# Scores of 256 indexed tokens against 16384 experts: the tokens become the stationary operand, 512 expert columns move

## The chip, the cores and the metric

One Trainium2 chip, one of its cores. The program is one launch that computes a whole layer. The metric is the time of the launch on the device in microseconds (us).

## The reference, cut to what matters

The layer is a hybrid of linear attention and windowed attention, followed by a feed-forward part (PEER) with 16384 experts. All of it is float32. 512 prompt positions and 64 sample positions make 576 tokens of 2048 features. Only the feed-forward part is touched here:

```python
def block(xt):                                   # tokens x 2048
    q = (xt @ w_q).reshape(TB, PEER_HEADS, 2, PEER_HALF)
    s = jnp.einsum('thpd,hpnd->thpn', q, sub_keys)
    sv, si = lax.top_k(s, K)                     # 16 of 128 keys, twice
    ...                                          # 16 of the 256 pairs, idx = 8 heads x 16 experts
    gate = jax.nn.softmax(best, axis=-1)
    u_e = u[idx]
    v_e = v[idx]
    act = jax.nn.gelu(jnp.einsum('td,ted->te', xt, u_e), approximate=False)
    coef = gate * act
    return jnp.einsum('te,ted->td', coef, v_e)
```

The kernel does not fetch the `u` rows of each token. It forms the products of every token with every expert's `u` row (up products), takes gelu of them, and uses only those that the token picked.

## The kernel before

Stages follow one another with a barrier between them: norm and projection, attention, `merge_and_query` (output projection and the queries), `route`, `experts`, `finish`.

The 576 tokens are in two parts. The first 256 are the indexed tokens (`SPARSE = 256`, two tiles of 128). Their up products are made in `route`, gelu of them is stored in a DRAM scratch (`hot_scratch`), and in `experts` GpSimd (POOL) gathers for each token the values that it picked, one element per token and slot. The other 320 tokens are dense and are handled in `experts`.

The experts are numbered row by row: 128 rows of 128 experts. `c.d.u_t` holds `u` as [row, feature within a chunk (partition), 16 chunks, expert of the row]. One row is 1 MB, 8 KB to a partition.

`route` runs, for each of the 128 rows `m`, this pipeline:

- SyncE (SP) loads the row into one of three raw buffers (`first_raw`, `other_raw`, `rt_raw`) when the split of row `m - 3` is done.
- ScalarE (ACT) rounds each half of it (8 of the 16 chunks) to `u[HI]`, two buffers (`first_hi`, `other_hi`), L1478, when TensorE is done with that half of row `m - 2` (`dotted`).
- The rest `u[LO] = raw - u[HI]` is made by POOL for rows 2 to 67 (L1531) and by VectorE (DVE) for later rows (L1685).
- TensorE (PE) multiplies, L1733: 16 chunks, three products each (hi hi, hi lo, lo hi, `PASSES`), 48 matmuls in all, 128 expert columns stationary and 256 tokens moving, in float32r, into bank 5 or 6 by parity of the row.
- ACT takes gelu of the bank (128 x 256, L1485) and stores it to `hot_scratch` (L1489), with two buffers.

Beside this, rows 8 to 67 are five groups of 12 rows, one for each token tile. PE makes the key scores of the next tile (L1713), DVE picks the top 16 (L1564 to L1623) and PE turns the picks of dense tiles over (L1723). Rows 68 to 127 are five groups of 12 rows (`group_rows`); in the first eight rows of each there is also a step of the gate arrays of 8 tokens: POOL makes 8 one-hot tiles (L1540, two buffers), DVE makes the other factor (L1695), PE multiplies them (L1748, 8 matmuls of 128 x 128) and ACT copies them out (L1501). POOL begins a step when the arrays two steps before are done:

```python
pool.wait_ge(arrayed, n + 1)
for t in range(STEP):
    ... first[:, n % 2, t, :] ...
```

After the eighth step of a group SP stores 4 MB of gates (L1447). In program order ACT does in each row: gelu of the row, second half of row `m + 2`, the store, the array copy, first half of row `m + 3`. PE's program has a wait for the bank ahead of each row and a wait for the split ahead of each half.

The last lines of `merge_and_query` load the first two rows, and the stage `experts` begins with the first rows again for the 320 dense tokens; the loads that bring them are at the end of `route`.

Of the kernel before, what the change touches and what calls it, by code (L numbers as in the profile page):

```python
# [12 lines left out]
P = 128  # L13
# [342 lines left out]
def merge_and_query(nc, c, slots):  # L356

    ctx, sb, sem = stage(nc)
    with ctx:
# [995 lines left out]

def route(nc, c, raw, u):
# [3 lines left out]
    with ctx:  # L1360
# [25 lines left out]
        hot = sb("rt_hot", [P, 2, SPARSE])  # L1386
# [7 lines left out]
        raw_here, hot_stored = [[sem(f"rt_{x}{s}") for s in range(n)] for x, n in (("raw_here", 3), ("hot_stored", 2))]  # L1394
# [6 lines left out]
        halves = [slice(h * (KC // 2), (h + 1) * (KC // 2)) for h in range(2)]  # L1401
        stored_hot = sparse_hot(c).rearrange("(r e t) -> r e t", e=P, t=SPARSE)
# [24 lines left out]
        def _(sp):  # L1427
            def load(g, m, row):
                sp.sem_inc(c.held, 1)
                sp.dma_start(raw[m % 3][:, :, :], c.d.u_t[bass.ds(row, 1)].rearrange("a p k e -> (a p) k e")).then_inc(raw_here[m % 3], 16)  # L1430

            def row(g, m):
                sp.wait_ge(u_split_pool, m * 2 + 6)
                load(0, m + 3, m + 3)

            def group_row(g, m):
                j = m - LATE
                sp.wait_ge(u_split_dve, g * (2 * GROUP_ROWS) + (j * 2 + 6))
                if isinstance(g, int) and row_of(g, m) + 3 >= N_KEYS:
                    if row_of(g, m) + 3 < N_KEYS + FIRST_ROWS:  # L1440
                        load(g, m + 3, row_of(g, m) + 3 - N_KEYS)
                else:
                    load(g, m + 3, row_of(g, m) + 3)
# [8 lines left out]
            load(0, FIRST_ROWS, FIRST_ROWS)  # L1452
            rows(0, LATE, row)
            group_rows(sp, group_row)
            for s in range(2):
                sp.wait_ge(hot_stored[s], 8 * N_KEYS + 16)
# [3 lines left out]
        def _(act):  # L1460
# [13 lines left out]
            def u_hi(g, m, h):  # L1474
# [48 lines left out]
            group_rows(act, group_row)  # L1523

# [791 lines left out]
```

## Time and profile before

| | |
|---|---|
| time, median of 3 runs | 3973.15 us (3971.87 to 3973.25) |
| profiled execution, span from first to last instruction | 3969.7 us |
| PE busy in the span | 3681.4 us (93%) |
| DVE, ACT, POOL busy | 2548.7, 1268.9, 1846.2 us |
| up products of `route` (L1733), first to last start | 1255.2 to 2097.3 us of the span |
| instructions | 67705 |

The profile is one execution. Its span is 3.45 us below the median of the runs; no time of its own outside the span is given for it. A matmul's duration in a row is its latency; since matmuls are pipelined, the pace is read from the difference of starts.

### The profile page before, as it was taken

How to read it: one execution, taken by the hardware profiler on the slowest of the kernel's cores; microseconds unless marked ns; L12 is line 12 of the kernel's file. 1: busy time of each engine (PE TensorE's matmuls, PEld its weight loads, DVE VectorE, ACT ScalarE, POOL GpSimd, SP SyncE). 2: the span in 40 equal slices, each digit the busy share in tenths (PEclk: the TensorE clock that was granted, in tenths of full speed). 3: DMA queues.
4: the chain of work that ended last, by engine and by line, in shares of the span. 5: the costliest groups of instructions: out<-in, count | busy, mean ns of one | idle time of the engine just before them, and what ended most of it. 6: DMA issues, size and time to landing. Idle time of an engine off the chain costs nothing. (4 is left out here: it accounts for less than half of the span.)

```text
span 3969.7 us, 67705 instructions
## 1 busy us (share of the span) xinstructions
PE 3681.4 (93%) x26136; PEld 3596.4 (91%) x26136; DVE 2548.7 (64%) x3174; ACT 1268.9 (32%) x1334; POOL 1846.2 (47%) x1209
## 2 busy tenths in 40 slices
PE   6999957578998999999999999999999999999995
PEld 6999945458998999999999999999999999999995
DVE  5222145443555999444446888888887888888886
ACT  3111024312333444444443333333323332333322
POOL 1110133200102999988873555555554655455551
PEclk9999967668999999999999999999999999999998
DMA  4332111135554666555557888888888988888877
GB/s 167 112 113 107 32 57 34 53 90 196 175 171 162 202 204 203 192 208 199 207 219 271 312 309 312 308 312 307 308 315 291 331 304 317 309 308 301 320 289 249
DMA packets 257047, 880.71 MB, mean 222 GB/s; under 512 B 27279, under 2 KB 109839, under 8 KB 180064
## 3 DMA queue, kind: packets, MB, share of 16 engines
q1 hardware_dynamic: 187568, 572.01, 42.0%
q0 software_dynamic: 50208, 288.11, 18.6%
q10 hardware_dynamic: 19152, 18.96, 1.4%
q8 instruction: 79, 1.29, 0.1%
q14 instruction: 40, 0.33, 0.0%
HBM read 813.62 MB, written 65.31 MB: 221 GB/s over the span
## 5 line engine op out<-in xcount | busy, mean ns | idle before, releaser
L1866 POOL DMA_INDIRECT fetched<-in_v,at x256 | 521.0, 2035 | 627.5 <-DVE total L1983 573.8
L2051 PE MATMUL bank<-coef_hi,act_hi 128*128 128x320 f32 x2048 | 633.8, 309 | 10.7 <-DVE coef_lo L1970 6.1
L1983 DVE SCALAR_TENSOR_TENSOR total<-fetched,coef_s,total 128x2048 f32<-128x2048 f32 x256 | 600.6, 2346 | 65.5 <-issue 60.1
L2051 PE MATMUL bank<-coef_hi,act_lo 128*128 128x320 f32 x2048 | 632.5, 309 | 0.0
L2051 PE MATMUL bank<-coef_lo,act_hi 128*128 128x320 f32 x2048 | 632.5, 309 | 0.0
L1870 POOL DMA_INDIRECT hot_s<-hot_scratch,at x256 | 411.0, 1605 | 241.2 <-DVE coef_s L1976 164.8
L108 PE MATMUL bank<-act_hi,first_hi 128*128 128x320 f32 (+1 forms) x1408 | 432.8, 307 | 25.8 <-DVE first_lo L445 21.4
L108 PE MATMUL bank<-act_hi,other_hi 128*128 128x320 f32 (+1 forms) x1408 | 428.9, 305 | 4.1 <-DVE other_lo L445 4.1
L108 PE MATMUL bank<-act_lo,first_hi 128*128 128x320 f32 (+1 forms) x1408 | 431.9, 307 | 0.0
L108 PE MATMUL bank<-act_hi,first_lo 128*128 128x320 f32 (+1 forms) x1408 | 431.7, 307 | 0.0
L108 PE MATMUL bank<-act_lo,other_hi 128*128 128x320 f32 (+1 forms) x1408 | 428.2, 304 | 0.0
L108 PE MATMUL bank<-act_hi,other_lo 128*128 128x320 f32 (+1 forms) x1408 | 428.1, 304 | 0.0
L1918 ACT ACTIVATE hot<-bank 128x320 f32<-128x320 f32 x128 | 55.9, 437 | 1113.0 <-PE bank L108 1103.5
L2051 PEld LDWEIGHTS bank<-coef_hi,act_hi 128*128 128x128 f32 x2048 | 384.6, 188 | 11.9 <-DVE act_lo L1959 5.1
L1540 POOL TENSOR_SCALAR rt_first<-rt_number,picks_t 128x128 f32<-128x128 f32 x320 | 354.2, 1122 | 66.8 <-PE bank L1748 66.7
L2051 PEld LDWEIGHTS bank<-coef_lo,act_hi 128*128 128x128 f32 x2048 | 384.6, 188 | 0.0
L2051 PEld LDWEIGHTS bank<-coef_hi,act_lo 128*128 128x128 f32 x2048 | 384.5, 188 | 0.0
L1959 DVE TENSOR_TENSOR act_lo<-raw_v,act_hi 128x2048 fp32r<-128x2048 f32 x128 | 293.5, 2293 | 137.5 <-ACT act_hi L1914 137.5
L1733 PE MATMUL bank<-act_hi,first_hi 128*128 128x256 f32 x1024 | 290.3, 284 | 12.6 <-PEq L1755 9.7
L108 PEld LDWEIGHTS bank<-act_hi,first_hi 128*128 128x128 f32 x1408 | 267.6, 190 | 27.3 <-issue 12.0
L1733 PE MATMUL bank<-act_hi,other_hi 128*128 128x256 f32 x1024 | 288.1, 281 | 3.7 <-POOL other_lo L1531 3.7
L1733 PE MATMUL bank<-act_lo,first_hi 128*128 128x256 f32 x1024 | 287.2, 280 | 0.0
(373 smaller groups left out, 9199.3 us busy)
## 6 DMA issues: line engine op xcount, KB each, us to landing
raw_v<-in_v SPq DMA_DIRECT2D x128, 1024.0 KB, 6.7
first_raw<-in_u_t SPq DMA_DIRECT2D x107, 1024.0 KB, 5.1
other_raw<-in_u_t SPq DMA_DIRECT2D x106, 1024.0 KB, 5.5
rt_raw<-in_u_t SPq DMA_DIRECT2D x43, 1024.0 KB, 5.1
gates_scratch<-rt_space SPq DMA_DIRECT2D x5, 4096.0 KB, 12.2
gates<-gates_scratch SPq DMA_DIRECT2D x64, 320.0 KB, 7.4
space<-in_w_in SPq DMA_DIRECT2D x7, 2496.0 KB, 9.4
first_raw<-in_w_out SPq DMA_DIRECT2D x16, 1024.0 KB, 4.9
```

What stands on the lines that cost most here:

```text
L108: last = pe.matmul(out, stationary(a, k), moving(b, k), start=(k == 0 and n == 0), stop=(k == KC - 1 and n == len(PASSES) - 1))
L1540: last = pool.tensor_scalar(first[:, n % 2, t, :], number[:, :], c.picks_t[:, 0, at:at + 1], c.picks_t[:, 2, at:at + 1], ALU.is_equal, ALU ...
L1733: last = pe.matmul(c.bank[:, 5 + s, 0:SPARSE], u[a][s][:, k, :], c.act[b][:, k, 0:SPARSE], start=(k == 0 and n == 0), stop=(k == KC - 1 an ...
L1866: pool.indirect_dma_start(fetched[:, k % 2, :], None, c.d.v, bass.IndirectOffsetOnAxis(ap=at[:, s, k:k + 1], axis=0)).then_inc(fetched_her ...
L1870: pool.indirect_dma_start(hot_s[:, k:k + 1], None, row_elements, bass.IndirectOffsetOnAxis(ap=at[:, s, FETCH + k:FETCH + k + 1], axis=0)). ...
L1918: act.activation(hot[:, r, :], c.bank[:, r % 2, 0:DENSE], ACT.Gelu).then_inc(hot_ready, 1)
L1959: dve.tensor_tensor(v_slot(LO, s), raw_v[:, s].rearrange("e r (a d) -> e (r a) d", d=SPARSE), v_slot(HI, s).bitcast(F32), ALU.subtract).th ...
L1983: dve.scalar_tensor_tensor(out=total[:, :], in0=fetched[:, k % 2, :], scalar=coef_s[:, k:k + 1], in1=total[:, :], op0=ALU.mult, op1=ALU.ad ...
L2051: last = pe.matmul(c.bank[:, 4 + m, 0:DENSE], v_chunk(a, q % 2, r, m), coef[z][:, r, :], start=(r == 0 and n == 0), stop=(r == ROWS - 1 an ...
```

## The change

The roles of the operands of the up products are exchanged. A bundle of four expert rows (`U_ROWS`, 512 experts) is worked on together, in four steps. Step `q` of a bundle takes features of chunks `4q` to `4q + 3` of all four rows, so that one load is again 1 MB, now in pieces of 2 KB (four to a partition). PE loads 128 tokens of one chunk as the stationary operand and moves 512 expert columns, 4 pieces of 128; each of the two token tiles gathers its sums over the four steps in one full bank. So a step has 2 tiles x 4 chunks x 3 products = 24 matmuls of 512 columns. The halves of a step are two chunks each; in each half tile 0 comes first, then tile 1.

The banks 5, 6 and 7 are used in turn. ACT takes gelu of 128 x 512 twice in four steps: of tile 0 at the end of the bundle (as soon as its last product is done, semaphore `first_tile`), of tile 1 in the next step. There is one `hot` buffer, so each gelu waits until the store before it has landed. The last one uses `space` and is put after the last row, behind the wait for the last gates store. `hot_scratch` is now [token, expert], and the address of an element is `token * 16384 + expert` in place of `expert * 256 + token`.

```diff
--- before.py
+++ after.py
@@ merge_and_query, loads
-                    src = c.d.u_t[t - steps]
-                sp.dma_start(raw[t % 2][:, :, :], src).then_inc(raw_here[t % 2], 16)
+                    src = u_chunk(c, 0, t - steps)
+                dst = raw[t % 2][:, :, :] if t < steps else raw[t % 2].rearrange("p (r k) e -> p r k e", r=U_ROWS)
+                sp.dma_start(dst, src).then_inc(raw_here[t % 2], 16)
...
+U_ROWS = 4
+U_COLS = U_ROWS * P
+EXPERTS = N_KEYS * P
+
+def u_chunk(c, group, quarter):
+    return c.d.u_t[bass.ds(group * U_ROWS, U_ROWS), :, 4 * quarter:4 * quarter + 4, :].rearrange("r p k e -> p r k e")
...
+        def by_row(buffer):
+            return buffer.rearrange("p (r k) e -> p r k e", r=U_ROWS)
+
+        def half_of(buffer, h):
+            return by_row(buffer)[:, :, 2 * h:2 * h + 2, :]
+
+        def group_at(g, m):
+            return g * (GROUP_ROWS // U_ROWS) + m // U_ROWS
+
+        def sums_at(g, m, tile):
+            return group_at(g, m) * SPARSE_TILES + tile
+
+        def sums_bank(m, tile):
+            return c.bank[:, 5 + (m // U_ROWS * SPARSE_TILES + tile) % 3, 0:U_COLS]
...
@@ ScalarE
-                act.activation(u[HI][m % 2][:, halves[h], :], raw[m % 3][:, halves[h], :], ACT.Copy).then_inc(u_rounded, 1)
+                act.activation(half_of(u[HI][m % 2], h), half_of(raw[m % 3], h), ACT.Copy).then_inc(u_rounded, 1)
+            def hot_of(g, m, tile, dst):
+                act.wait_ge(hot_stored, sums_at(g, m, tile) * 16 + 16)
+                if tile == 0:
+                    act.wait_ge(first_tile, group_at(g, m) + 1)
+                else:
+                    act.wait_ge(dotted, row_of(g, m) * 2 + 6)
+                act.sem_inc(c.held, 1)
+                act.activation(dst, sums_bank(m, tile), ACT.Gelu).then_inc(hot_ready, 1)
+
+            def store_hot(g, m, tile, src):
+                act.wait_ge(hot_ready, sums_at(g, m, tile) + 4)
+                act.sem_inc(c.held, 1)
+                act.dma_start(stored_hot[tile * P:(tile + 1) * P, bass.ds(group_at(g, m) * U_COLS, U_COLS)], src).then_inc(hot_stored, 16)
             def row(g, m, arrays=False):
-                s = m % 2
-                act.wait_ge(hot_stored[s], row_of(g, m) * 8 + 8 * (2 - s))
+                ends, begins = m % U_ROWS == U_ROWS - 1, m % U_ROWS == 0 and m > 0
+                if ends:
+                    hot_of(g, m, 0, hot[:, :])
+                if begins:
+                    hot_of(g, m - 1, 1, hot[:, :])
                 act.wait_ge(dotted, row_of(g, m) * 2 + 6)
-                act.sem_inc(c.held, 1)
-                act.activation(hot[:, s, :], c.bank[:, 5 + s, 0:SPARSE], ACT.Gelu).then_inc(hot_ready, 1)
                 u_hi(g, m + 2, 1)
-                act.wait_ge(hot_ready, row_of(g, m) + 3)
-                act.sem_inc(c.held, 1)
-                act.dma_start(stored_hot[bass.ds(row_of(g, m), 1)].rearrange("a e t -> (a e) t"), hot[:, s, :]).then_inc(hot_stored[s], 16)
+                if ends:
+                    store_hot(g, m, 0, hot[:, :])
+                if begins:
+                    store_hot(g, m - 1, 1, hot[:, :])
...
             group_rows(act, group_row)
+            act.wait_ge(gates_stored, 16 * GROUPS + 16)
+            hot_of(GROUPS - 1, LATE + GROUP_ROWS - 1, 1, space[:, 0:U_COLS])
+            store_hot(GROUPS - 1, LATE + GROUP_ROWS - 1, 1, space[:, 0:U_COLS])
@@ GpSimd and VectorE: the same subtraction on half_of(...) in place of halves[h]
@@ VectorE, addresses
-                dve.scalar_tensor_tensor(out=expert[:, 1, :], in0=expert[:, 0, :], scalar=float(SPARSE),
+                dve.scalar_tensor_tensor(out=expert[:, 1, :], in0=expert[:, 0, :], scalar=1.0,
...
-            dve.tensor_tensor(own[:, :], c.ident[:, :], number[:, :], ALU.mult).then_inc(token_ready, 1)
+            dve.scalar_tensor_tensor(out=own[:, :], in0=c.ident[:, :], scalar=float(EXPERTS), in1=number[:, :],
+                                     op0=ALU.mult, op1=ALU.mult).then_inc(token_ready, 1)
@@ TensorE
             def dots(g, m, split, done):
-                s = m % 2
-                pe.wait_ge(hot_ready, row_of(g, m) + 1)
+                quarter = m % U_ROWS
                 for h in range(2):
                     pe.wait_ge(split, g * (2 * GROUP_ROWS) + ((m - done) * 2 + h + 5))
-                    for k in range(KC)[halves[h]]:
-                        for n, (a, b) in enumerate(PASSES):
-                            last = pe.matmul(c.bank[:, 5 + s, 0:SPARSE], u[a][s][:, k, :], c.act[b][:, k, 0:SPARSE],
-                                             start=(k == 0 and n == 0), stop=(k == KC - 1 and n == len(PASSES) - 1))
+                    begins, ends = quarter == 0 and h == 0, quarter == U_ROWS - 1 and h == 1
+                    for tile in range(SPARSE_TILES):
+                        if begins:
+                            pe.wait_ge(hot_ready, sums_at(g, m, tile) + 1)
+                        for k in range(2 * h, 2 * h + 2):
+                            for n, (a, b) in enumerate(PASSES):
+                                last = pe.matmul(sums_bank(m, tile), c.act[a][:, 4 * quarter + k, tile * P:(tile + 1) * P],
+                                                 by_row(u[b][m % 2])[:, :, k, :],
+                                                 start=(begins and k == 0 and n == 0), stop=(ends and k == 3 and n == len(PASSES) - 1))
+                        if ends and tile == 0:
+                            last.then_inc(first_tile, 1)
                     last.then_inc(dotted, 1)
```

## Rows read from the trace of the kernel before

**Rows 1.** The page: busy time of the engines, share of the span, instructions.

```profile
PE 3681.4 (93%) x26136; PEld 3596.4 (91%) x26136; DVE 2548.7 (64%) x3174; ACT 1268.9 (32%) x1334; POOL 1846.2 (47%) x1209
```

**Rows 2.** Stretches of `route`: us, then busy time of PE, PEld, DVE, ACT, POOL.

```profile
1300.00:1370.00 70.00, 69.28 (x602) 68.81 (x601) 69.34 (x230) 34.23 (x41) 65.69 (x25) 1.00 0.62 204
...
1950.00:2050.00 100.00, 93.95 (x798) 92.91 (x797) 44.95 (x37) 41.54 (x50) 84.65 (x76) 1.00 0.56 202
```

**Rows 3.** Waits within `route`: us in total, times, longest.

```profile
POOL rt_first L1540 <- PE bank L1748: 66.7, 5, 16.9
...
PE bank L1748 <- issue: 20.1, 21, 1.4
...
PE bank L1733 <- POOL other_lo L1531: 3.7, 4, 1.4
```

**Rows 4.** PE in order of time: 256 columns, 34 matmuls in a row, first and last.

```profile
1500.00 0.28 PE L1733 MATMUL bank<-act_hi,other_hi 128*128 128x256 f32 x1
...
1503.89 0.28 PE L1733 MATMUL bank<-act_hi,other_hi 128*128 128x256 f32 x1
```

**Rows 5.** PE in order of time: 288 columns, 22 in a row, first and last.

```profile
1230.12 0.29 PE L108 MATMUL bank<-act_hi,other_hi 128*128 128x288 f32 x1
...
1232.92 0.29 PE L108 MATMUL bank<-act_hi,first_hi 128*128 128x288 f32 x1
```

**Rows 6.** PE in order of time: 320 columns, 21 in a row, first and last.

```profile
2399.98 0.31 PE L2051 MATMUL bank<-coef_lo,act_hi 128*128 128x320 f32 x1
...
2402.92 0.31 PE L108 MATMUL bank<-act_hi,other_hi 128*128 128x320 f32 x1
```

**Rows 7.** PE in order of time after a wait: 14 starts in a row, first and last.

```profile
1662.08 0.41 PE L1733 MATMUL bank<-act_hi,first_lo 128*128 128x256 f32 x1
...
1664.85 0.35 PE L1733 MATMUL bank<-act_hi,first_hi 128*128 128x256 f32 x1
```

**Rows 8.** POOL in order of time, two rows of the first tile group.

```profile
1311.58 7.54 POOL L1531 TENSOR_TENSOR first_lo<-other_raw,first_hi 128x1024 fp32r<-128x1024 f32 x2 [2.35 <-ACT first_hi L1478]
1319.08 8.86 POOL L1531 TENSOR_TENSOR other_lo<-rt_raw,other_hi 128x1024 fp32r<-128x1024 f32 x2
```

**Rows 9.** Gate arrays of the last group, and the array before: PE in order of time.

```profile
1986.00 1.95 PE L1748 MATMUL bank<-rt_first,query_t 128*128 128x128 f32 x16
2016.05 1.95 PE L1748 MATMUL bank<-rt_first,query_t 128*128 128x128 f32 x16
2023.49 1.95 PE L1748 MATMUL bank<-rt_first,query_t 128*128 128x128 f32 x16
...
2073.05 1.95 PE L1748 MATMUL bank<-rt_first,query_t 128*128 128x128 f32 x16
```

**Rows 10.** POOL in order of time, same group: the six steps after the first array.

```profile
2018.10 54.42 POOL L1540 TENSOR_SCALAR rt_first<-rt_number,picks_t 128x128 f32<-128x128 f32 x48 [15.35 <-PE bank L1748]
```

**Rows 11.** Groups by line, ACT: a function over 512 columns of a bank.

```profile
L883 ACT ACTIVATE prompt_ebd<-bank 128x512 f32<-128x512 f32 x4 | 2.4, 603 | 0.0
```

**Rows 12.** POOL copies of 256 columns, in two pieces and in one.

```profile
L855 POOL COPY space<-space 128x256 f32<-128x256 f32 x4 | 1.6, 401 | 0.0
L854 POOL COPY prompt_k_t<-prompt_k_t 128x256 f32<-128x256 f32 x4 | 1.6, 401 | 0.0
```

**Rows 13.** The page, issues: KB each, median us to landing.

```profile
raw_v<-in_v SPq DMA_DIRECT2D x128, 1024.0 KB, 6.7
first_raw<-in_u_t SPq DMA_DIRECT2D x107, 1024.0 KB, 5.1
```

**Rows 14.** Line L1489, 1300 to 1650 us: stores of gelu, issue to landing.

```profile
DMA to landing us min/median/max: 1.7/3.4/5.8
```

**Rows 15.** The end of `route`, and the first load of `experts`.

```profile
2097.73 0.39 ACT L1485 ACTIVATE rt_hot<-bank 128x256 f32<-128x256 f32 x1 [1.34 <-PE bank L1733]
...
2098.23 0.34 ACTq L1489 DMA_DIRECT2D hot_scratch<-rt_hot  x1
...
2101.39 0.33 SPq L1810 DMA_DIRECT2D first_raw<-in_u_t  x1
```

More of the change, by code:

```diff
@@ L1385, in route @@
         total = sb("rt_total", [P, 2, PHEADS])
-        hot = sb("rt_hot", [P, 2, SPARSE])
+        hot = sb("rt_hot", [P, U_COLS])
         raw = raw + [sb("rt_raw", [P, KC, P])]
@@ L1393, in route @@
         keyed = sem("rt_keyed")
-        raw_here, hot_stored = [[sem(f"rt_{x}{s}") for s in range(n)] for x, n in (("raw_here", 3), ("hot_stored", 2))]
+        raw_here = [sem(f"rt_raw_here{s}") for s in range(3)]
+        hot_stored, first_tile = sem("rt_hot_stored"), sem("rt_first_tile")
         u_rounded, u_split_pool, u_split_dve, dotted, hot_ready = (
@@ L1400, in route @@
         four = [P, PHEADS, TOPK, TOPK]
-        halves = [slice(h * (KC // 2), (h + 1) * (KC // 2)) for h in range(2)]
-        stored_hot = sparse_hot(c).rearrange("(r e t) -> r e t", e=P, t=SPARSE)
+        stored_hot = sparse_hot(c).rearrange("(t e) -> t e", e=EXPERTS)
+        def by_row(buffer):
[8 more added lines that the diff above has]
+            return c.bank[:, 5 + (m // U_ROWS * SPARSE_TILES + tile) % 3, 0:U_COLS]
         def rows(begin, end, row):
@@ L1427, in _, with load, load_row @@
         def _(sp):
-            def load(g, m, row):
+            def load(g, m):
                 sp.sem_inc(c.held, 1)
-                sp.dma_start(raw[m % 3][:, :, :], c.d.u_t[bass.ds(row, 1)].rearrange("a p k e -> (a p) k e")).then_inc(raw_here[m % 3], 16)
+                sp.dma_start(by_row(raw[m % 3]), u_chunk(c, group_at(g, m), m % U_ROWS)).then_inc(raw_here[m % 3], 16)
+            def load_row(m, n):
+                sp.sem_inc(c.held, 1)
+                sp.dma_start(raw[m % 3][:, :, :], c.d.u_t[n]).then_inc(raw_here[m % 3], 16)
             def row(g, m):
                 sp.wait_ge(u_split_pool, m * 2 + 6)
-                load(0, m + 3, m + 3)
+                load(0, m + 3)
             def group_row(g, m):
@@ L1440, in group_row @@
                     if row_of(g, m) + 3 < N_KEYS + FIRST_ROWS:
-                        load(g, m + 3, row_of(g, m) + 3 - N_KEYS)
+                        load_row(m + 3, row_of(g, m) + 3 - N_KEYS)
                 else:
-                    load(g, m + 3, row_of(g, m) + 3)
+                    load(g, m + 3)
                 if j == GROUP_STEPS:
@@ L1451, in _ @@
             sp.dma_start(number[:, :], c.d.number).then_inc(const_here, 16)
-            load(0, FIRST_ROWS, FIRST_ROWS)
+            load(0, FIRST_ROWS)
             rows(0, LATE, row)
             group_rows(sp, group_row)
-            for s in range(2):
-                sp.wait_ge(hot_stored[s], 8 * N_KEYS + 16)
+            sp.wait_ge(hot_stored, 16 * (N_KEYS // U_ROWS * SPARSE_TILES) + 16)
             sp.wait_ge(gates_stored, 16 * GROUPS + 16)
@@ L1529, in u_lo @@
                     pool.wait_ge(u_rounded, m * 2 + (h + 1))
-                    at = slice(None), halves[h], slice(None)
-                    pool.tensor_tensor(u[LO][m % 2][at], raw[m % 3][at], u[HI][m % 2][at].bitcast(F32), ALU.subtract).then_inc(u_split_pool, 1)
+                    pool.tensor_tensor(half_of(u[LO][m % 2], h), half_of(raw[m % 3], h), half_of(u[HI][m % 2], h).bitcast(F32),
+                                       ALU.subtract).then_inc(u_split_pool, 1)
             rows(FIRST_ROWS, LATE, u_lo)
@@ L1653, in _ @@
             dve.sem_inc(gates_stored, 16)
-            for s in range(2):
-                dve.sem_inc(hot_stored[s], 16)
+            dve.sem_inc(hot_stored, 16)
             dve.wait_ge(const_here, 48)
-            dve.tensor_tensor(own[:, :], c.ident[:, :], number[:, :], ALU.mult).then_inc(token_ready, 1)
+            dve.scalar_tensor_tensor(out=own[:, :], in0=c.ident[:, :], scalar=float(EXPERTS), in1=number[:, :],
+                                     op0=ALU.mult, op1=ALU.mult).then_inc(token_ready, 1)
             dve.wait_ge(token_ready, 1)
@@ L1660, in _ @@
             dve.wait_ge(token_ready, 2)
-            dve.tensor_scalar(token[:, 1:2], token[:, 0:1], float(P), None, ALU.add).then_inc(token_ready, 1)
+            dve.tensor_scalar(token[:, 1:2], token[:, 0:1], float(P * EXPERTS), None, ALU.add).then_inc(token_ready, 1)
             dve.wait_ge(token_ready, 3)
@@ L1683, in u_lo @@
                     dve.sem_inc(c.held, 1)
-                    at = slice(None), halves[h], slice(None)
-                    dve.tensor_tensor(u[LO][m % 2][at], raw[m % 3][at], u[HI][m % 2][at].bitcast(F32), ALU.subtract).then_inc(u_split_dve, 1)
+                    dve.tensor_tensor(half_of(u[LO][m % 2], h), half_of(raw[m % 3], h), half_of(u[HI][m % 2], h).bitcast(F32),
+                                      ALU.subtract).then_inc(u_split_dve, 1)
             wide = [P, STEP, N_KEYS]
@@ L1754, in _ @@
             pe.sem_inc(dotted, 4)
-            pe.sem_inc(hot_ready, 2)
+            pe.sem_inc(hot_ready, 3)
             rows(0, 1, row)
```

## The prediction

> **What bounds the kernel now.** I read the page first: PE is busy for 93% of the span [rows 1], so the kernel ends earlier only if PE gets through its program faster or waits less. The 6144 matmuls of L1733 run from 1255 to 2097 us, so `route` is the stage to read, and I cut it into stretches. In the part with the token tiles PE is busy for 69.28 of 70 us, DVE for 69.34 and POOL for 65.69: three engines near their limit. In the part with the gate arrays PE has 93.95 of 100 and POOL 84.65 [rows 2]. The waits say who is late [rows 3]. In the tile part PE waits for POOL's split four times, 3.7 us together. In the array part it waits 21 times, 20.1 us, for something that the profile does not name, ahead of L1748.
>
> That second wait can be named from the order of time. From the first array of a group to its eighth it takes 57.0 us (2016.05 to 2073.05); at PE's own pace, 7.44 us from array to array where nothing is late, seven of them would take 52.1 [rows 9]. POOL starts its third step when the first array is done and needs 54.42 us for six steps without a pause [rows 10]. So from the first to the eighth array POOL sets the pace, seven rows of each group. From the eighth array to the next first it is 30.05 us, five rows and one array at PE's pace, and POOL waits (66.7 us in five times [rows 3]). PE sets the pace in 68 rows before the groups and in five rows for each of five groups (for the last, the four at its end and one at its head): 93 of 128. A faster PE is worth something only there.
>
> In the tile part POOL gives way when DVE runs wide operations: two rows of it take 16.40 us [rows 8] where PE takes 11.3, and there PE runs into it, by up to 1.4 us. Such a burst comes once in each of five tiles and covers some three rows, so about 15 of the 93 give nothing back. POOL's 65.69 of 70 us also says that the part can't become more than some 4.3 us in 70 shorter.
>
> **PE's rate, the term that decides.** Before, a row is 48 matmuls of 256 columns; after, a step is 24 of 512. The columns are the same, 12288. What changes is what a matmul costs beyond its columns.
>
> The 34 starts of 256 columns are 3.89 us over 33 intervals, 117.9 ns each [rows 4]. 288 columns: 2.80 over 21, 133.3 ns [rows 5]. 320 columns: 2.94 over 20, 147.0 ns [rows 6]. At 2.4 GHz the columns alone are 106.7, 120.0 and 133.3 ns, so the excess is 11.2, 13.3 and 13.7 ns. No row has 512 columns in this type. Two readings:
>
> - *The excess belongs to the columns.* Per column it is 0.4604, 0.4630 and 0.4594 ns, equal to 0.8%. Then 512 columns take 235.7 ns and the step is 5.66 us, the 5.66 of now (48 x 117.9). Nothing is gained.
> - *The excess belongs to the instruction and its weight load.* Then 512 columns take 213.3 + 13.7 = 227.0 ns and the step is 5.45 us, 0.21 less.
>
> For the first: the excess grows from 256 to 320 as the columns do, and it is gone at the 1.2 GHz level, where 13 intervals take 2.77 us, 213.1 ns each, exactly the columns [rows 7]; a fixed cost would rather stay. For the second: from 288 to 320 it hardly grows. A constant for all three misses by 1.3 ns to either side, a constant rate by 0.6. I take the first; the second is a rival. The bounds for a matmul are 213.3 ns (no excess, as at the low level) and 237.1 ns (the rate of 288 columns).
>
> The Trainium skill (TensorE: Matmul & The Clock Gate, Back-to-back issue gap) has a fixed cost per matmul, N/2.4 + 2.5 ns, in the warm state. For 256 columns that would be 109.2 ns, and this trace has 117.9, so the rule does not hold as it stands for these matmuls. By it 512 columns would be an estimated 215.8 ns, the step 5.18 us, and the kernel some 35 us faster, 3938 us.
>
> **The other edits.**
>
> *Rounding and splitting in pieces.* ACT, DVE and POOL do the same 1024 elements a half, now in four pieces of 256. POOL copies 256 columns in two pieces in 401 ns and in one piece in 401 [rows 12]. I take nothing. As an upper bound, at 5% on POOL the bursts would grow by 0.8 us each, 4 us in all.
>
> *Gelu.* 128 of 0.39 us [rows 15] become 64 of about 0.60 [rows 11]; ACT has half of its time free, so the 12 us that it saves are not on the path. It moves: before, a matmul group could not reuse its bank before the gelu of two rows back, now it has three banks and four rows. Nothing is late there.
>
> *One hot buffer.* Tile 1's gelu waits for the landing of tile 0's store, and behind it in ACT's queue are the second half of the rounding for the row after next and the array copy. The store goes out about 0.3 us after the end of a bundle, and lands 1.7 to 5.8 us after issue, 3.4 in the median [rows 14]; the gelu's turn is at about 3.9 us, and its successor is not due before 5.7. The median fits; the longest makes the successor about 1 us late. The split that hangs on it is needed a row and a half after its release, of which ACT and POOL use some 3.9 of 8.5 us, so it is hidden outside the bursts. I take 0; bound 2 us in each of five bursts, 10 us.
>
> *Loads of 2 KB pieces.* The nearest row is `raw_v`, also 1 MB in 2 KB pieces: 6.7 us to landing against 5.1 [rows 13], in a busier stage. A load has two rows from its issue, 11 us. Hidden; without that cover it would be at most 1.6 us a row.
>
> *The end of `route`.* Here nothing covers. PE's last product frees ACT at 2097.73; the store of gelu went out at 2098.23, and the next stage's first load is at 2101.39 [rows 15]. After: the tile 0 store goes out at about 2098.0, lands 1.7 us later at the earliest [rows 14], and only then comes the gelu of tile 1 (0.6), 0.2 to its store, 1.7 to its landing: 2102.2 in place of 2099.9. I take +2.4 us; bounds +1 (another engine's last split holds the barrier now) and +6 (both stores take the median 3.4).
>
> *The rest.* Address scale and gather: same instructions, same number of elements. Nothing.
>
> **Sum.** 128 steps at unchanged pace, 0; end +2.4. On the profiled span 3969.7 + 2.4 = 3972.1. The median is 3.45 us above that span, so 3975.5 us.
>
> **Rivals.**
>
> *A fixed cost per matmul (faster).* 0.21 us less in 93 - 15 = 78 rows is 16.4 us; in the other 50 POOL gives the time back as PE's wait. With the end, -14.0: 3959 us. With no excess at all the step is 5.12 us; POOL's limit then caps the tile part, and about 37 us go: 3936. It passes the bound of 0.2% from 5.5 ns saved per 512 columns. For it speaks the flat step from 288 to 320, against it the rate and the low clock. 0.37.
>
> *The pieces of the moving operand cost (slower).* The new operand is four pieces of 128 columns; all matmuls of this size now stream one piece. If a quarter of the 11.2 ns goes to each of three further pieces, a matmul is 8.4 ns longer, the step 0.20 us, 93 rows 18.8: 3994 us. If each whole 11.2 did, 4050. It decides from 2.5 ns per matmul. No row speaks for it; other engines stream pieces at no cost. 0.10.
>
> *The single hot buffer holds ACT (slower).* The 10 us of above: 3985 us. The median landing speaks against it. 0.05.
>
> **How the numbers follow.** Forecast 0.48, with its own range 3970 to 3981. 0.2% is 7.9 us, which is about what a measurement tells from no change. Faster is the first rival, 0.37; slower the other two less the part of them that stays under the bound, 0.13; the rest is same, 0.50. The range 3948 to 3989 takes in the forecast, the fixed cost from 13.7 ns down to about 8, and the held ACT; it leaves out the skill's rule and the dear pieces, together under 0.2.
>
> **What the profile after would show.** Starts of the 512 columns 235 to 237 ns apart in a run without waits; 227 says fixed cost, over 239 says pieces. From the first to the eighth array still 57 us, and 30.0 from the eighth to the first (29.0 with the fixed cost). PE's waits for POOL's split still a few us, more if the step is shorter. From PE's last product of `route` to the first load of `experts` 6.0 us in place of 3.7. Wrong is the forecast above all if the first of these is not as said.

## The result, and the profile after

The changed kernel takes 3966.7 us in the median of 20 runs (3961.5 to 3972.8); the kernel before takes 3972.7 us in 20 runs beside it (3969.3 to 3977.0). The ratio is 0.9985, with a 95% interval of 0.9978 to 0.9991: 3.6 to 8.7 us faster. The forecast was 3975.5 us, 2.8 us slower. The interval excludes no change, so the sign of the forecast was wrong. A later set of runs of the same kernel gave 0.9987 (0.9978 to 0.9996).

The page of the changed kernel answers to [rows 1]. PE's busy time is the same, with 3072 matmuls fewer. POOL is busy for 19.5 us less, and 11.0 of them are in one group, L1588 (L1540 before), its operation on 128 columns: 320 of them take 1086 ns in the mean, and 1122 before. No edit touches it.

```profile
PE 3682.5 (93%) x23064; PEld 3452.5 (87%) x23064; DVE 2552.0 (64%) x3174; ACT 1268.2 (32%) x1270; POOL 1826.7 (46%) x1209
...
L1588 POOL TENSOR_SCALAR rt_first<-rt_number,picks_t 128x128 f32<-128x128 f32 x320 | 343.2, 1086 | 67.8 <-PE bank L1802 67.7
```

PE in order of time answers to [rows 4]: the first and the last of 18 matmuls of 512 columns, 3.97 us over 17 intervals, 233.5 ns each.

```profile
1499.86 0.39 PE L1784 MATMUL bank<-first_hi,act_hi 128*128 128x512 f32 x1
...
1503.83 0.40 PE L1784 MATMUL bank<-other_hi,act_lo 128*128 128x512 f32 x1
```

The next view answers to [rows 9]: the eight gate arrays of the third group, PE in order of time.

```profile
1837.58 1.95 PE L1802 MATMUL bank<-rt_first,query_t 128*128 128x128 f32 x16
1844.97 1.95 PE L1802 MATMUL bank<-rt_first,query_t 128*128 128x128 f32 x16
1852.36 1.95 PE L1802 MATMUL bank<-rt_first,query_t 128*128 128x128 f32 x16
1860.43 2.02 PE L1802 MATMUL bank<-rt_first,query_t 128*128 128x128 f32 x16 [0.52 <-issue]
1868.57 2.02 PE L1802 MATMUL bank<-rt_first,query_t 128*128 128x128 f32 x16 [0.51 <-issue]
1876.71 2.02 PE L1802 MATMUL bank<-rt_first,query_t 128*128 128x128 f32 x16 [0.51 <-issue]
1884.85 2.02 PE L1802 MATMUL bank<-rt_first,query_t 128*128 128x128 f32 x16 [0.51 <-issue]
1892.32 1.95 PE L1802 MATMUL bank<-rt_first,query_t 128*128 128x128 f32 x16
```

Here lies the gain. From the first to the eighth it is 54.74 us, where this group took 56.96 before. Two intervals are 7.39 us, PE's own pace. Four end in a wait of 0.5 us (8.07, 8.14, 8.14, 8.14), and the last is 7.47. In the third group before, the same intervals were 7.44, 7.44, 8.10, 8.95, 8.84, 8.17 and 8.02. The last group, the one of [rows 9], gains less: it takes 56.20 us in place of 57.0, and two of its intervals are still 8.92.

The stages, from the start times in the profiled executions (us):

| | before | after |
|---|---|---|
| first product of `route` to first array | 413.6 | 412.0 |
| first array to last array | 404.2 | 394.4 |
| last array to first product of `experts` | 28.9 | 31.2 |
| from there to the end | 1867.7 | 1871.9 |

The last line is no effect of the change that I can show: over all kernels below it goes from 1867.4 to 1874.5, for those with 256 columns (1867.7 to 1872.4) as for those with 512.

### The profile page after: what moved, and what is told of

The parts are those of the page before. It is cut to its first block and busy times, and to the rows that moved or that the text cites. A ratio compares the mean times of both kernels' runs of the same rounds, so it can differ in the third digit from the quotient of the medians.

```text
span 3966.0 us, 61268 instructions
## 1 busy us (share of the span) xinstructions
PE 3682.5 (93%) x23064; PEld 3452.5 (87%) x23064; DVE 2552.0 (64%) x3174; ACT 1268.2 (32%) x1270; POOL 1826.7 (46%) x1209
## 5 line engine op out<-in xcount | busy, mean ns | idle before, releaser
L1924 POOL DMA_INDIRECT hot_s<-hot_scratch,at x256 | 399.8, 1562 | 243.5 <-DVE coef_s L2030 167.1
L1588 POOL TENSOR_SCALAR rt_first<-rt_number,picks_t 128x128 f32<-128x128 f32 x320 | 343.2, 1086 | 67.8 <-PE bank L1802 67.7
L108 PEld LDWEIGHTS bank<-act_hi,other_hi 128*128 128x128 f32 x1408 | 264.0, 188 | 5.3 <-DVE other_lo L446 5.2
L108 PEld LDWEIGHTS bank<-act_lo,first_hi 128*128 128x128 f32 x1408 | 267.7, 190 | 0.0
L108 PEld LDWEIGHTS bank<-act_hi,first_lo 128*128 128x128 f32 x1408 | 267.7, 190 | 0.0
```

What stands on the lines that cost most here:

```text
L108: last = pe.matmul(out, stationary(a, k), moving(b, k), start=(k == 0 and n == 0), stop=(k == KC - 1 and n == len(PASSES) - 1))
L1588: last = pool.tensor_scalar(first[:, n % 2, t, :], number[:, :], c.picks_t[:, 0, at:at + 1], c.picks_t[:, 2, at:at + 1], ALU.is_equal, ALU ...
L1924: pool.indirect_dma_start(hot_s[:, k:k + 1], None, row_elements, bass.IndirectOffsetOnAxis(ap=at[:, s, FETCH + k:FETCH + k + 1], axis=0)). ...
```

## What makes POOL faster: three reasons

The edits leave POOL's work in the array part alone. These reasons remained: the gelu, which no longer stands ahead of ScalarE's rounding in each row (the phase of VectorE against POOL); the splits in four pieces; and PE's step, 0.05 us shorter (5.60 us in place of 5.65 from start to start). I looked at one interval that waits for POOL, the fourth of the second group. Before, in order of time (ACT, DVE, then one POOL instruction):

```profile
1777.88 0.38 ACT L1485 ACTIVATE rt_hot<-bank 128x256 f32<-128x256 f32 x1 [1.76 <-PE bank L1733]
1778.16 1.05 ACT L1478 ACTIVATE other_hi<-other_raw 128x1024 fp32r<-128x1024 f32 x1
...
1779.35 1.23 DVE L1685 TENSOR_TENSOR other_lo<-other_raw,other_hi 128x1024 fp32r<-128x1024 f32 x1 [1.87 <-ACT other_hi L1478]
1780.51 1.23 DVE L1695 TENSOR_TENSOR query_t<-rt_number,picks_t 128x1024 f32<-128x1024 f32 x1
...
1779.68 2.64 POOL L1540 TENSOR_SCALAR rt_first<-rt_number,picks_t 128x128 f32<-128x128 f32 x1
```

The same interval after; the first POOL row holds two instructions, of which the first, undisturbed, is 0.79 us.

```profile
1775.55 1.06 ACT L1507 ACTIVATE other_hi<-other_raw 128x1024 fp32r<-128x1024 f32 x1 [0.87 <-PE bank L1784]
...
1776.75 1.30 DVE L1732 TENSOR_TENSOR other_lo<-other_raw,other_hi 128x1024 fp32r<-128x1024 f32 x1 [1.64 <-ACT other_hi L1507]
1778.14 1.30 DVE L1743 TENSOR_TENSOR query_t<-rt_number,picks_t 128x1024 f32<-128x1024 f32 x1
...
1776.54 2.18 POOL L1588 TENSOR_SCALAR rt_first<-rt_number,picks_t 128x128 f32<-128x128 f32 x2
1778.70 1.41 POOL L1588 TENSOR_SCALAR rt_first<-rt_number,picks_t 128x128 f32<-128x128 f32 x1
```

A POOL instruction that starts while a VectorE operation runs ends some 0.6 us after that operation. After, the second of the two starts at 1777.31, within the split, which ends at 1778.05; it ends at 1778.72. The next starts at 1778.70, within the factor, which ends at 1779.44; it ends at 1780.11. Before, POOL's instruction starts at 1779.68, within the split (to 1780.58), and the factor (from 1780.51) follows without a gap, so that it is held over both, to 1782.32. It takes 2.64 us and loses 1.85 against an undisturbed one. After, a gap of 0.09 us lets one through in between: two lose 0.62 each, 1.24 together. The third VectorE operation of a row costs POOL 0.91 before and 0.71 after, since POOL's instruction meets it later. Together that is 0.8 us a row: 8.95 and 8.15.

By the Trainium skill (SBUF — State Buffer, Who interferes with whom) a VectorE instruction with two SBUF inputs contends with a GpSimd instruction that reads SBUF, the ports that the two share are an exclusive lock, and the order of issue decides who is blocked. For POOL the rows agree: the instruction that POOL had begun before the split took its 0.79 us, and the one that began within it waited for its end. For VectorE they don't. The split of before starts at 1779.35, within a POOL instruction that runs to 1779.69, and takes 1.23 us, as it does with POOL idle; in the array part of that kernel the operations that start 0.3 to 0.7 us into a POOL instruction take 1.22 to 1.23 us, and those that start 0.1 to 0.3 us into one up to 1.42; the longest of all is 1.53. So VectorE loses 0.3 us at most, and POOL bears the rest.

The waits show the sum of it, answering to [rows 3]: PE's wait ahead of the arrays was 20.1 us in 21 times, and is 8.2 us shorter.

```profile
POOL rt_first L1588 <- PE bank L1802: 67.7, 5, 16.7
...
PE bank L1802 <- issue: 11.9, 20, 1.3
```

## The experiments

**PE's rate by itself.** A stage was added between the merged weights and `route`, with trains of 48 matmuls:

```diff
+            run(512, w[:, 0, 0:P], flat[:, 0:512])
+            for n in (128, 192, 256, 320, 384, 448, 512):
+                run(n, w[:, 0, 0:P], flat[:, 0:n])
+            run(512, w[:, 0, 0:P], x.rearrange("p (r k) e -> p r k e", r=4)[:, :, 1, :])
+            run(256, x[:, 0, :], w[:, 1, 0:256])
+            run(512, x[:, 0, :], w[:, 1, 0:512])
```

> The kernel before with a stage of its own between the merged weights and the route: trains of 48 matmuls, one [128x128] f32r weight each, with a moving operand of 512 columns (a warm-up), then 128, 192, 256, 320, 384, 448 and 512 contiguous columns, then 512 columns taken as four pieces of 128, then 256 and 512 columns of the activations under an up chunk. Theory of the prediction (the excess over columns at 2.4 GHz belongs to the columns): the pitch is about 1.10 to 1.15 times N/2.4, 512 columns take 233 to 236 ns, 128 about 59 ns. Rival (a fixed cost of 11 to 14 ns for each matmul): 512 columns take about 227 ns, 128 about 66 ns. Pieces of the moving operand: if they cost, the four-piece train is slower than the contiguous one of 512; the changed kernel's pitch of 233.4 ns says that they do not. The rest of the kernel is as before; its total is longer by the trains, about 100 us.

The total of the one run was 4068.9 us, 94.5 us longer, by the trains. The granted clock was 1.00 in all of them. PE in order of time, middle stretches of seven trains; the interval is the time less one matmul, over the count less one:

```profile
1265.77 4.40 PE L1361 MATMUL bank<-first_hi,act_hi 128*128 128x128 f32 x38
1276.80 4.47 PE L1361 MATMUL bank<-first_hi,act_hi 128*128 128x256 f32 x38
1281.70 6.47 PE L1361 MATMUL bank<-first_hi,act_hi 128*128 128x320 f32 x43
1288.77 7.41 PE L1361 MATMUL bank<-first_hi,act_hi 128*128 128x384 f32 x41
1297.28 9.05 PE L1361 MATMUL bank<-first_hi,act_hi 128*128 128x448 f32 x44
1307.71 9.49 PE L1361 MATMUL bank<-first_hi,act_hi 128*128 128x512 f32 x40
1318.21 10.43 PE L1361 MATMUL bank<-first_hi,act_hi 128*128 128x512 f32 x44
```

Mean intervals of the last 30 of each train: 111.6 ns for 128 and for 192 columns, 113.3 for 256, 146.7 for 320, 176.7 for 384, 202.2 for 448, 233.3 for 512, and 233.3 again for 512 in four pieces. With an up chunk stationary, as before the change, 256 columns take 117.8 and 512 take 228.9 ns. So with the tokens stationary, as after the change, the reading that the prediction took is right from 320 columns on (0.451 to 0.460 ns a column), the pieces of the moving operand cost nothing, and 227 ns are not reached. The other two trains show that the change does two things to the pace which the prediction took for one: the wider operand alone would save 6.7 ns for every 512 columns (228.9 in place of 2 x 117.8), and the exchange of the operands gives 4.4 of them back (233.3 in place of 228.9). Why the exchange costs that, no run shows. What I expected of 128 columns (59 ns) is wrong: under 256 columns the interval stops falling at 111.6 ns.

**The splits in pieces alone.** The kernel before, with the new halves for rounding and splitting:

```diff
-    pool.tensor_tensor(u[LO][m % 2][at], raw[m % 3][at], ...)
+    pool.tensor_tensor(half_of(u[LO][m % 2], h), half_of(raw[m % 3], h), ...)
```

(the same on ACT and DVE, and PE takes the features in that order)

> The kernel before, with rounding and splitting in the new halves (four pieces of 256 elements in place of 1024 contiguous ones), and the matmuls of a row in that order of features; everything else as before, 256 columns moving and a gelu in every row. If the four-piece access is what made POOL's and DVE's steps shorter, the array rows that wait for POOL fall from 8.95 to 8.15 us, first to eighth array from 57.0 to 54.8 us, and the time is 9 us shorter (3964). If only the place of the gelu matters, or the matmuls' own rate, it is as before within 2 us (3971 to 3974).

3975.9 us against 3974.4, ratio 1.0002 (0.9993 to 1.0011). From the first to the eighth array 57.31, 55.54, 57.14, 57.12 and 57.23 us. The pieces are not the reason.

**The gelu behind the rounding, in the kernel before.**

```diff
+                act.wait_ge(dotted, row_of(g, m) * 2 + 6)
+                u_hi(g, m + 2, 1)
                 act.wait_ge(hot_stored[s], row_of(g, m) * 8 + 8 * (2 - s))
-                act.wait_ge(dotted, row_of(g, m) * 2 + 6)
                 act.sem_inc(c.held, 1)
                 act.activation(hot[:, s, :], c.bank[:, 5 + s, 0:SPARSE], ACT.Gelu).then_inc(hot_ready, 1)
-                u_hi(g, m + 2, 1)
```

> The kernel before, with ScalarE's rounding of a row's second half put ahead of the gelu in place of behind it; nothing else. Theory now (phase): with the gelu of 0.38 us ahead of it, the rounding, and with it VectorE's second split, comes so late that the split and the factor of the arrays run back to back and hold one POOL instruction over both; without it they hold two shorter ones, and a row that waits for POOL has one POOL instruction less of delay. Then the array rows fall from 8.95 to about 8.15 us, first to eighth array from 57.0 to about 54.8 us, and the time is 8 to 10 us shorter (about 3964). Rival (the shorter time comes from the pieces, or from TensorE's shorter step of 5.60 in place of 5.64 us): unchanged within 2 us. Third: the order sets the gelu back and holds nothing, so there is no loss on any theory.

3968.7 us against 3974.4, ratio 0.9981 (0.9972 to 0.9990), 4.0 to 11.1 us faster with these moved lines alone. Its arrays of the third group, first, fourth to eighth:

```profile
1840.33 1.95 PE L1748 MATMUL bank<-rt_first,query_t 128*128 128x128 f32 x16
...
1863.32 2.02 PE L1748 MATMUL bank<-rt_first,query_t 128*128 128x128 f32 x16 [0.51 <-issue]
1871.49 2.02 PE L1748 MATMUL bank<-rt_first,query_t 128*128 128x128 f32 x16 [0.49 <-issue]
1879.56 2.02 PE L1748 MATMUL bank<-rt_first,query_t 128*128 128x128 f32 x16 [0.60 <-issue]
1887.73 2.02 PE L1748 MATMUL bank<-rt_first,query_t 128*128 128x128 f32 x16 [0.50 <-issue]
1895.04 1.95 PE L1748 MATMUL bank<-rt_first,query_t 128*128 128x128 f32 x16
```

54.71 us, rows of 8.07 to 8.17, with 256 columns and a PE step as before. The last group again gains less: 56.13 us, with two rows of 8.93 and 8.94. The array part is 395.5 us (404.2 before), 8.7 us shorter. In the interval looked at above, VectorE's split still follows the start of the rounding by 1.2 us, but both come 0.25 us earlier than in the kernel before; a gap of 0.1 us opens between split and factor, and the POOL instruction there takes 1.40 us in place of 2.64:

```profile
1779.10 1.29 DVE L1685 TENSOR_TENSOR other_lo<-other_raw,other_hi 128x1024 fp32r<-128x1024 f32 x1 [1.65 <-ACT other_hi L1478]
1780.49 1.30 DVE L1695 TENSOR_TENSOR query_t<-rt_number,picks_t 128x1024 f32<-128x1024 f32 x1
...
1779.66 1.40 POOL L1540 TENSOR_SCALAR rt_first<-rt_number,picks_t 128x128 f32<-128x128 f32 x1
```

**The delay put back into the changed kernel**, in two sizes. First:

```diff
                 act.wait_ge(dotted, row_of(g, m) * 2 + 6)
+                if not ends and not begins:
+                    act.wait_ge(token_ready, 3)
+                    act.activation(own[:, 160 * (m % 2):160 * (m % 2) + 160], c.act[HI][:, 0, 0:160].bitcast(F32), ACT.Copy)
                 u_hi(g, m + 2, 1)
```

> The changed kernel, with a dummy operation of ScalarE (160 columns, about 0.3 us) ahead of the rounding of the second half in the rows that have no gelu there: the delay that the gelu gave before. It is work added, and no result is used. Theory now (phase): the array rows that wait for POOL go back from 8.15 to about 8.95 us, first to eighth array from 54.8 to about 57 us, and the time is 7 to 10 us longer than the changed kernel's, about 3974. Rival (the pieces or TensorE's step shortened them): it stays at 3965 to 3967, as the rounding is waited for by nothing else on the path.

3968.0 us, ratio 0.9985 (0.9976 to 0.9994): as the changed kernel. My number was missed. The groups take 55.57, 54.79, 54.80, 54.76 and 57.08 us; in the last three rows take 8.93, in the first one takes 8.86. In the rows that had the idle operation the rounding came only 0.09 us later (the operation starts 0.16 us earlier than the rounding had, and each costs 0.25), and two rows in four had none. So the dose was doubled:

```diff
+                if arrays:
+                    act.activation(c.bank[:, 4, 256 * (m % 2):256 * (m % 2) + 256], c.act[HI][:, 0, 0:256].bitcast(F32), ACT.Copy)
                 u_hi(g, m + 2, 1)
```

> The changed kernel with an idle operation of ScalarE (256 columns into a free bank, about 0.38 us) ahead of the rounding of the second half in every row that has an array. It is work added, and no result is used. The one before it (160 columns) moved the rounding by 0.09 us only, as the operation starts 0.15 us before the rounding would, and it left out two rows in four; this one moves it by about 0.2 us, as the gelu did in the kernel before, in all. Theory (the place of VectorE's split against its factor): the two come to overlap by a few hundredths again and hold one POOL instruction over both, the rows that wait for POOL go from 8.15 to 8.95 us, first to eighth array from 54.8 to about 57 us, and the time is 8 to 11 us longer than the changed kernel's (3975 to 3978). Rival (the matmuls' shorter step, 5.60 for 5.64 us, decides): rows stay at 8.15 us and the time at 3966 to 3968.

3973.6 us against 3975.6 of the kernel before, ratio 0.9997 (0.9988 to 1.0006); the changed kernel's is 0.9985 (0.9978 to 0.9991), so some 5 us went. The two intervals overlap, and the trace decides. Arrays of the third group, first, fourth to eighth:

```profile
1838.82 1.95 PE L1804 MATMUL bank<-rt_first,query_t 128*128 128x128 f32 x16
...
1861.68 2.02 PE L1804 MATMUL bank<-rt_first,query_t 128*128 128x128 f32 x16 [0.52 <-issue]
1870.60 2.02 PE L1804 MATMUL bank<-rt_first,query_t 128*128 128x128 f32 x16 [1.30 <-issue]
1878.74 2.02 PE L1804 MATMUL bank<-rt_first,query_t 128*128 128x128 f32 x16 [0.51 <-issue]
1887.65 2.02 PE L1804 MATMUL bank<-rt_first,query_t 128*128 128x128 f32 x16 [1.29 <-issue]
1895.12 1.95 PE L1804 MATMUL bank<-rt_first,query_t 128*128 128x128 f32 x16
```

Every second row is back at 8.92 us, in the last group all three: 56.3 us in four groups and 57.0 in the last, and the array part is 401.3 us, 6.9 longer than in the changed kernel. In the interval looked at above, the fourth of the second group and again 8.91 us, split and factor stand end to end (1776.63 and 1777.87, 1.23 us each), and the POOL instruction there takes 2.56 us. So the place of ScalarE's rounding gives and takes these microseconds. Against PE's last product of the half, the edit to the kernel before had brought it forward by 0.21 us; the doubled dose sets it back by 0.16, the first one by 0.08. The pace between (8.14) in every second row I had not expected. There a POOL instruction starts 0.13 us ahead of the factor and takes its 0.79 us undisturbed; in the kernel before, in the same place, it starts 0.06 us ahead of it and is held, 1.83 us. The lead alone doesn't settle it, though: of the POOL instructions of all profiles here that start 0.11 to 0.14 us ahead of such a VectorE operation, 11 of 47 are held.

**POOL out of the way, in both kernels.** Four buffers of the first one-hot operand, two of them in a part of `query_t` that is free by then:

```diff
-                pool.wait_ge(arrayed, n + 1)
+                if n == 2:
+                    pool.wait_ge(query_ready, TILES)
+                pool.wait_ge(arrayed, max(n - 1, 1))
...
-                    last = pool.tensor_scalar(first[:, n % 2, t, :], ...
+                    last = pool.tensor_scalar(firsts[n % 4][:, t, :], ...
...
```

(PE reads `firsts[j % 4]` in the same way.) In the kernel before:

> The kernel before with four buffers of the first one-hot operand in place of two, so that POOL works up to four arrays ahead; nothing else. Theory (POOL's pace sets the third to sixth row of a group, and nothing else does): all seven intervals between the arrays of a group are 7.4 us (a row of 5.64 and an array of 1.8), first to eighth array 52.1 in place of 56.4 to 57.1 us, and over five groups 22 to 25 us are gained: 3949 to 3952. If POOL has no time to work ahead (it needs 8 x 8.95 = 71.6 of 82 us in a group, so it should), the gain is less, and arrays late in the groups still wait. Rival (the rows are slowed by VectorE or by the port that POOL and VectorE share, and POOL's wait only shows it): the intervals stay above 8 us, and the gain is under 5 us.

In the changed kernel:

> The changed kernel with four buffers of the first one-hot operand. If the gain of the change over the kernel before came from POOL's shorter rows (8.15 for 8.95 us), it must vanish here, where POOL is hidden in both: this kernel and the one before with four buffers are then within 3 us (the change keeps 0.04 us in each of 128 rows, 5 us at most, and loses 2.4 at the end of the route). First to eighth array 51.7 us (7.39 each) in place of 54.8, gain over the changed kernel 14 to 17 us: 3949 to 3952. Rival (the gain is the matmuls' own): 7 to 9 us faster than the kernel before with four buffers, about 3942.

3953.6 and 3951.2 us on one chip, where the kernel before has 3975.6; ratios 0.9949 (0.9935 to 0.9962) and 0.9939 (0.9925 to 0.9952). The first and the eighth array of the third group, in the kernel before with four buffers:

```profile
1835.32 1.95 PE L1753 MATMUL bank<-rt_first,query_t 128*128 128x128 f32 x16
...
1887.40 1.95 PE L1753 MATMUL bank<-query_t 128*128 128x128 f32 x16
```

and in the changed one:

```profile
1831.32 1.95 PE L1807 MATMUL bank<-rt_first,query_t 128*128 128x128 f32 x16
...
1883.05 1.95 PE L1807 MATMUL bank<-query_t 128*128 128x128 f32 x16
```

52.08 and 51.73 us: seven rows at PE's pace, 7.44 and 7.39. So in four groups it was POOL alone that held the rows. The first group has 57.7 and 55.5 us: POOL comes to it straight from the token tiles and has no lead. With POOL hidden the array parts are 386.2 and 381.6 us, 4.6 apart in place of 9.8. Of the 4.6, 2.2 are in the first group, where POOL is not hidden, and the rest is PE's own pace. So in the trace POOL's part of the gain is gone where POOL is hidden. The times alone don't show it: they differ by 2.4 us, and five runs each can tell that neither from nothing nor from 6.

**The end of `route` alone**, in the changed kernel: for the last row, the first tile's store and the second tile's gelu go ahead of the last rounding. The gelu is written to `space`, as in the changed kernel, but no longer waits for the landing of the first tile's store.

```diff
+                at_end = isinstance(g, int) and row_of(g, m) == N_KEYS - 1
+                if at_end:
+                    store_hot(g, m, 0, hot[:, :])
+                    act.wait_ge(gates_stored, 16 * GROUPS + 16)
                 act.wait_ge(dotted, row_of(g, m) * 2 + 6)
+                if at_end:
+                    act.activation(space[:, 0:U_COLS], sums_bank(m, 1), ACT.Gelu).then_inc(hot_ready, 1)
+                    store_hot(g, m, 1, space[:, 0:U_COLS])
                 u_hi(g, m + 2, 1)
...
             group_rows(act, group_row)
-            act.wait_ge(gates_stored, 16 * GROUPS + 16)
-            hot_of(GROUPS - 1, LATE + GROUP_ROWS - 1, 1, space[:, 0:U_COLS])
-            store_hot(GROUPS - 1, LATE + GROUP_ROWS - 1, 1, space[:, 0:U_COLS])
```

> The changed kernel, with the last gelu of the second tile written into the free part of the arrays' buffer ahead of the last rounding, so that it doesn't wait for the first tile's store to leave the one hot buffer. Theory: ScalarE reaches the first load of the expert stage 3.7 us instead of 6.1 us after the last product, the time from the last array to the first product of the experts falls from 31.2 to about 29 us, and the whole is 2 to 2.5 us shorter than the changed kernel (3964). Rival (the load's own 5 us to landing and the rounding behind it set the start whatever ScalarE does): unchanged within 0.5 us.

3965.5 us, ratio 0.9977 (0.9968 to 0.9986). Against the changed kernel's 0.9985 this cannot be told from nothing; the trace can. ScalarE at the end, and the first load of `experts`; the changed kernel:

```profile
2087.38 1.06 ACT L1507 ACTIVATE other_hi<-first_raw 128x1024 fp32r<-128x1024 f32 x1 [0.82 <-PE bank L1784]
2087.48 0.34 ACTq L1521 DMA_DIRECT2D hot_scratch<-rt_hot  x1
2089.59 0.60 ACT L1516 ACTIVATE rt_space<-bank 128x512 f32<-128x512 f32 x1 [1.15 <-DMA hot_scratch<-rt_hot]
2090.29 0.34 ACTq L1521 DMA_DIRECT2D hot_scratch<-rt_space  x1
...
2093.48 0.33 SPq L1864 DMA_DIRECT2D first_raw<-in_u_t  x1
```

and with the edit:

```profile
2084.34 0.60 ACT L1535 ACTIVATE rt_space<-bank 128x512 f32<-128x512 f32 x1 [0.64 <-PE bank L1788]
2085.03 0.34 ACTq L1521 DMA_DIRECT2D hot_scratch<-rt_space  x1
2085.52 1.06 ACT L1507 ACTIVATE other_hi<-first_raw 128x1024 fp32r<-128x1024 f32 x1 [0.59 <-ACT rt_space L1535]
...
2088.91 0.33 SPq L1868 DMA_DIRECT2D first_raw<-in_u_t  x1
```

From the operation that PE's last product releases to the load it is 4.6 us in place of 6.1 (3.7 before [rows 15]), and from the last array to the first product of `experts` 29.6 in place of 31.2. 1.6 us came back, not 2.3: the rounding now starts 1.2 us after that product, and VectorE's split behind it ends 1.0 us before the load.

**Both together, and the changed kernel again.**

> The changed kernel with both: four buffers of the first one-hot operand, and the last gelu into the arrays' buffer. If the two gains lie in different stretches (groups of arrays; end of the route), they add up: 14 to 17 us from the first and 2 to 2.5 us from the second, 3947 to 3950 us, and first to eighth array 51.7 us in four groups. Rival (the rows now end earlier and the store or the load of the end of the route collides with something else): no more than the four buffers alone, 3951.

> The changed kernel itself, on the chip of the run before it, to put the kernels that were derived from it beside it. It should come out 5 to 8 us under the kernel before again (3966 to 3969), with rows that wait for POOL of 8.15 us in four groups; the last group, where one or two rows took 8.92 us, may differ from execution to execution on the theory that a few hundredths of a microsecond decide which of two paces a row takes.

3951.5 us (0.9945, 0.9931 to 0.9958) and 3966.8 us (0.9987, 0.9978 to 0.9996). In the trace both savings are there (array part 380.9 us, end of `route` 29.6), but the time is not below that of the four buffers alone, which ran on another chip: 1.6 us is less than the jitter of the rest. The changed kernel's array part was 395.2 us (394.4 in the first profile), its groups 55.56, 54.78, 54.75, 54.74 and 56.19 us, once more with the fast pace in the three in the middle. Against both kernels of the comparison the four buffers are the better version, with or without the other edit.

## Why the prediction was wrong, step by step

- *POOL's pace in the array part, "still 57 us".* This step failed, and it holds most of the miss. I took POOL's rate as given, since no edit touched POOL's array work. The rate depends on where VectorE's three operations of a row fall, and that on ScalarE, whose gelu the change moves. I had priced the moved gelu at nothing ("nothing is late there"), as ACT had half its time free; its 0.2 us of delay was on nobody's path and decided the phase. The array part fell by 9.8 us. The first two intervals, at PE's pace, give 0.10 us in each of five groups, and the four stretches from eighth to first array 1.1 us together, 1.6 in all; the other 8.2 are POOL's, as much as PE's wait ahead of the arrays fell (20.1 to 11.9). The moved gelu alone took 8.7 us from the array part of the kernel before.
- *"Seven rows of each group".* Wrong too. Each group's first two intervals are 7.44 us, since POOL has filled two buffers ahead; [rows 9] showed that with 2016.05 and 2023.49, and I read the sum only.
- *PE's rate.* Right in mechanism only in part, and off in size. The predicted interval was 235.7 ns; it is 233.4, the sum of two effects (wider operand, exchanged operands) of which the prediction saw one. The 117.9 ns of before, read over 33 intervals, are 117.8 in the rows without a wait. So a step takes 5.60 us in place of 5.65. It was summed as 0, and is 0.05 us in each row at PE's pace: 1.6 us in the array part, and 1.6 us less were found in the token tiles, where the second profile of the changed kernel is another 2.7 us lower (409.3 us), so that this part is only of that size.
- *A fixed cost per matmul* (227.0 ns, 3959 us) and *pieces of the moving operand* (3994 us): the pieces cost nothing, by the trains of matmuls, and the changed step keeps no fixed cost of that size (233.4 ns, not 227.0). The part of the excess that the wider operand does save, 6.7 ns, the exchange of the operands mostly takes back. The time came out between the forecast and the first of these rivals for another reason, so that 3966.7 lies in the stated range 3948 to 3989 by luck; it is outside the forecast's own 3970 to 3981.
- *Rounding and splitting in pieces, 0.* Right: 1.0002.
- *One hot buffer, 0.* The gelu does wait for the store, nine times, 7.8 us in all and 2.1 the longest, and no product is late for it. PE's waits for POOL's split of `other_lo` stay four, 4.2 us in place of 3.7 [rows 3].
- *The end of `route`, +2.4.* Right: 6.1 us in place of 3.7, and 31.2 in place of 28.9 from the last array.

The parts worked out here, 8.2 and 3.2 us less and 2.3 more, make 9.1 us less; the runs say 3.6 to 8.7. The rest is in stages that the change doesn't touch and that differ by more from execution to execution. What stays open is why the last group keeps rows of 8.92 us, two of them in both profiles of the changed kernel (in one of these split and factor stand end to end again, 2030.37 and 2031.58, and a POOL instruction takes 2.47 us), why the first group has one of 8.85 in the second profile alone, and how POOL's starts come to lie on one side of VectorE's or the other: I could read it off, not foretell it.

## What to carry to other kernels

An engine that sets the pace beside another that interferes with it has no rate of its own: before its rate is kept in a sum, look at when the other engine's operations fall within its instructions, and ask which edit moves them, even one in idle time. The surer remedy is a lead: two more buffers took some 20 us out of the kernel before, where the change took out some 6. And read every interval of a stretch, not only its first and last row.

## What the runs showed of the hardware

A POOL operation of 0.79 us that starts within a VectorE operation with two inputs ends 0.5 to 0.67 us after it, and two VectorE operations end to end held a single one for 2.56 and 2.64 us in the rows looked at. One that starts 0.03 to 0.08 us ahead of VectorE's is held as well (38 of 39 in all profiles here), at 0.11 to 0.14 us some are (11 of 47). VectorE itself takes 1.23 us with POOL idle, and at most 1.53 with POOL at work (array part of the kernel before). Matmuls of this type (the tokens stationary, 128 x 128, granted clock 1.00, so 2.4 GHz) keep 0.451 to 0.460 ns a column from 320 to 512 columns, and at 128 and 192 columns both stay at 111.6 ns; 512 columns take 233.3 ns with the tokens stationary and 228.9 with the up chunk.
